# Streaming w_out for each block and giving its room to the gather rings

## What was changed

`w_out` is no longer held on chip. Its 8 chunks of 128 rows are loaded again in each block, by ScalarE's DMA queue, into tiles of the work area: six early, after the delta net, and two after the attention. The U ring has 9 slots and the V ring 8. The norm weights that were multiplied into `w_out` once are now multiplied in where the mixed rows are copied back transposed. The delta-net half of the output norm moves into the first attention step. The last key block's second running-sum product is left out, since nothing reads it. The expert query is computed from the transposed `h` rather than from the normalized `hn`: `norm2_w` is multiplied into `w_q` once in block 0 (eight ScalarE instructions of 128x2048), and the row factor `rh` is applied when the scores are copied. `hn` is still made for the U dot products. The pairs of attention semaphores become one each. `ranked` uses two products with broadcast operands over 2048 elements and a contiguous reduction in place of 16 small ones and a strided reduction.

```diff
-RU, RV, RC = 5, 4, 6
+RU, RV, RC = 9, 8, 6
...
-        w_out_t = sb("w_out_t", [P, KC * D])
...
+        w_out_c = [T(n, 2) for n in (14, 16, 18, 20, 0, 2, 12, 22)]
+        W_EARLY = 6
...
# sync engine, mix_tail
-                sp.wait_ge(uw_done, b + 1)
-                sp.wait_ge(og_done, b + 1)
+                sp.wait_ge(z_done, 2 * t1)
+                sp.dma_start(x_in, x_blk[b]).then_inc(xb_landed, 16)
+                sp.wait_ge(out_done, b + 1)
                 sp.dma_start(norm2b, norm2_w[0:1, :].to_broadcast([P, D])).then_inc(n2_landed, 16)
...
-                sp.wait_ge(mix_done, b + 1)
                 sp.dma_start(T(0, 4), d_subT.rearrange("p h k -> p (h k)")).then_inc(sub_in_b, 16)
...
# scalar engine, mixing
+            def w_out_load(k, landed):
+                act.dma_start(w_out_c[k], w_out[0][P * k:P * k + P, :]).then_inc(landed, 16)
...
+                act.drain()
+                a.activation(sq_gdn, hn_t[b % 2][:, 512:1024], ACT.Square).then_inc(o_squared, 1)
+                for k in range(W_EARLY - 1):
+                    w_out_load(k, wout_early)
...
+                    if j == 0:
+                        act.wait_ge(o_meaned, 3 * b + 1)
+                        seed(y12[:, 8:12], ms12[:, 8:12], o_seeded)
+                        w_out_load(W_EARLY - 1, wout_early)
...
+                act.wait_ge(pv_done, 2 * (t0 + b + 1))
+                for k in range(W_EARLY, KC):
+                    w_out_load(k, wout_late)
...
+                if b == 0:
+                    act.wait_ge(wq_landed, 16)
+                    for k in range(KC):
+                        a.activation(w_q_sb[:, k, :], w_q_sb[:, k, :], ACT.Copy, scale=vecs[:, R_N2 + k:R_N2 + k + 1])
+                act.wait_ge(h_turned, b + 1)
+                a.activation(hT[:, 0:512], bank(rr, 0), ACT.Copy).then_inc(hT_act, 1)
...
-                                 ACT.Copy).then_inc(sc_copied, 1)
+                                 ACT.Copy, scale=rh).then_inc(sc_copied, 1)
...
# vector engine, ranked
-                    for n in range(TOPK):
-                        v.scalar_tensor_tensor(hot[:, n, :, :], heads(rank, PH), float(n),
-                                               top_f[:, :, c, n:n + 1].to_broadcast([P, PH, TOPK]), ALU.is_equal, ALU.mult)
+                    v.tensor_tensor(hot, heads(rank, PH).unsqueeze(3).to_broadcast([P, PH, TOPK, TOPK]),
+                                    iota16[:, :].unsqueeze(1).unsqueeze(1).to_broadcast([P, PH, TOPK, TOPK]), ALU.is_equal)
                     dve.drain()
-                    v.tensor_reduce(e, hot.rearrange("p j h k -> p h k j"), AX.X, ALU.add)
+                    v.tensor_tensor(hot, hot, top_f[:, :, c, :].unsqueeze(2).to_broadcast([P, PH, TOPK, TOPK]), ALU.mult)
+                    dve.drain()
+                    v.tensor_reduce(e, hot, AX.X, ALU.add)
...
# tensor engine, mixing
                     if j < b:
                         scores(j + 1)
-                    for hg in range(2):
-                        pe.wait_ge(arg_done[hg], t + 1)
-                        mm(bank(rr, hg), rest[:, :], att_sp[hg], False, True).then_inc(rest_done[hg], 1)
+                        for hg in range(2):
+                            pe.wait_ge(arg_done, 2 * t + hg + 1)
+                            mm(bank(rr, hg), rest[:, :], att_sp[hg], False, True).then_inc(rest_done, 1)
...
+                pe.wait_ge(wout_early, 16 * W_EARLY * (b + 1))
                 for n in range(2):
                     for k in range(KC):
-                        last = mm(bank(zz, n), mixT[:, k * P:(k + 1) * P], w_out_sb[:, k, n * HALF:(n + 1) * HALF],
+                        if n == 0 and k == W_EARLY:
+                            pe.wait_ge(wout_late, 16 * (KC - W_EARLY) * (b + 1))
+                        last = mm(bank(zz, n), mixT[:, k * P:(k + 1) * P], w_out_c[k][:, n * HALF:(n + 1) * HALF],
                                   k == 0, k == KC - 1)
...
-                pe.wait_ge(hn_done, b + 1)
-                turn(rr[:, :], hn_t[b % 2], KC).then_inc(hn_turned, 1)
+                pe.wait_ge(h_done, b + 1)
+                turn(rr[:, :], h_sb, KC).then_inc(h_turned, 1)
```

More of the change, by code:

```diff
@@ L296, in hybrid_layer_kernel @@
         w_q_sb = w_q_t[:, :].rearrange("p (k n) -> p k n", k=KC)
-        w_out_sb = w_out_t[:, :].rearrange("p (k n) -> p k n", k=KC)
         def T(n, m=1):
@@ L311, in hybrid_layer_kernel @@
         att_l, att_sp, att_u = [T(W), T(W + 3)], [T(W + 1), T(W + 4)], [T(W + 2), T(W + 5)]
-        sq_att, sq_gdn = T(W + 6), T(W + 7)
+        sq_att, sq_gdn = gate, gk
+        w_out_c = [T(n, 2) for n in (14, 16, 18, 20, 0, 2, 12, 22)]
+        W_EARLY = 6
         mixT = T(W, 2)
         h_sb = T(W + 2, 2)
-        sq_h = T(W + 4, 2)
-        hnT = T(W + 6, 2)
-        norm2b = T(W + 8, 2)
+        norm2b = T(W + 4, 2)
+        hT = T(W + 6, 2)
         pqT = heads(T(W + 8, 4), 2 * PH)
@@ L323, in hybrid_layer_kernel @@
         cand_b = flat[:, :, 64:NCAND].rearrange("p h (i j) -> p h i j", i=12)
-        hot = T(W + 8, 4).rearrange("p (j h k) -> p j h k", h=PH, k=TOPK)
+        hot = T(W + 8, 4).rearrange("p (h k j) -> p h k j", h=PH, k=TOPK)
         state = state_t[:, :]
@@ L367, in hybrid_layer_kernel @@
                                                             sem("ab_stored"))
-        wq_landed, wout_landed, wout_scaled = sem("wq_landed"), sem("wout_landed"), sem("wout_scaled")
+        wq_landed, wout_early, wout_late = sem("wq_landed"), sem("wout_early"), sem("wout_late")
         gdn_landed = sem("gdn_landed")
@@ L384, in hybrid_layer_kernel @@
         vj_landed = [sem("vj_landed0"), sem("vj_landed1")]
[L385 to L393, removed]
+        z_done = sem("z_done")
+        l_done = sem("l_done")
+        sp_done = sem("sp_done")
+        z_used = sem("z_used")
+        later_done = sem("later_done")
+        arg_done = sem("arg_done")
+        rest_done = sem("rest_done")
+        w_done = sem("w_done")
+        pv_done = sem("pv_done")
         o_squared, o_meaned, o_seeded, mix_done = sem("o_squared"), sem("o_meaned"), sem("o_seeded"), sem("mix_done")
@@ L398, in hybrid_layer_kernel @@
                                                            sem("h_meaned"), sem("h_seeded"))
-        hn_done, hn_turned, hnT_act, hnT_dve = sem("hn_done"), sem("hn_turned"), sem("hnT_act"), sem("hnT_dve")
+        hn_done, h_turned, hT_act, hT_dve = sem("hn_done"), sem("h_turned"), sem("hT_act"), sem("hT_dve")
         pq_done, pq_copied, sub_in_b = sem("pq_done"), sem("pq_copied"), sem("sub_in_b")
@@ L412, in hybrid_layer_kernel @@
         n1w = vecs[:, 0:8]
-        R_OUT, R_CONV, R_GOUT, R_Q, R_K = 8, 12, 60, 61, 62
+        R_OUT, R_CONV, R_GOUT, R_Q, R_K, R_N2 = 8, 12, 60, 61, 62, 64
         row_loads = [(vec_rows[0:8, :], norm1_w[0].rearrange("(k p) -> k p", p=P)),
@@ L416, in hybrid_layer_kernel @@
                      (vec_rows[R_CONV:R_CONV + 48, :], gdn_conv_w[0].rearrange("k (c p) -> (k c) p", p=P)),
+                     (vec_rows[R_N2:R_N2 + 8, :], norm2_w[0].rearrange("(k p) -> k p", p=P)),
                      (vec_rows[R_GOUT:R_GOUT + 1, :], gdn_out_norm_w[0:1, :]),
@@ L508, in key_loads @@
                 if j >= 2:
-                    sp.wait_ge(z_done[0], t - 1)
-                    sp.wait_ge(z_done[1], t - 1)
+                    sp.wait_ge(z_done, 2 * (t - 1))
                 elif j == 1:
@@ L515, in key_loads @@
                 if j >= 2:
-                    sp.wait_ge(pv_done[0], t - 1)
-                    sp.wait_ge(pv_done[1], t - 1)
+                    sp.wait_ge(pv_done, 2 * (t - 1))
                 sp.dma_start(v_t[j % 2], d_v[b - j]).then_inc(vj_landed[j % 2], 16)
@@ L562, in _ @@
             mix_loads(0)
-            sp.dma_start(w_out_sb, w_out[0].rearrange("(k p) n -> p k n", p=P)).then_inc(wout_landed, 16)
             for n in range(2):
@@ L860, in mixing @@
                     for hg in range(2):
-                        act.wait_ge(z_done[hg], t + 1)
+                        act.wait_ge(z_done, 2 * t + hg + 1)
                         a.activation(att_l[hg], bank(zz, hg), ACT.Abs)
@@ L865, in mixing @@
                         act.drain()
-                        a.activation(att_l[hg], att_l[hg], ACT.Ln, bias=1.0).then_inc(l_done[hg], 1)
+                        a.activation(att_l[hg], att_l[hg], ACT.Ln, bias=1.0).then_inc(l_done, 1)
+                    if j == 0:
+                        act.wait_ge(o_meaned, 3 * b + 1)
+                        seed(y12[:, 8:12], ms12[:, 8:12], o_seeded)
+                        w_out_load(W_EARLY - 1, wout_early)
                     at("key", j)
                     for hg in range(2):
-                        act.wait_ge(arg_done[hg], t + 1)
@@ L870, in mixing @@
-                        a.activation(att_u[hg], att_u[hg], ACT.Exp).then_inc(w_done[hg], 1)
-                for hg in range(2):
-                    act.wait_ge(pv_done[hg], t0 + b + 1)
```

(106 more changed lines are left out.)

6 lines of the change are left out of this document (removed).

## The program it belongs to

```python
h = x + W_out[ SBattn || GatedDeltaNet ](rms_norm(x, norm1_w))

def peer_ffn(hn, w_q, sub_keys_1, sub_keys_2, u_table, v_table):   # hn = rms_norm(h, norm2_w)
    q = (ht @ w_q).reshape(t, 8, 256)
    s1 = jnp.einsum('thd,hkd->thk', q[..., :128], sub_keys_1)      # 128 keys each
    s2 = jnp.einsum('thd,hkd->thk', q[..., 128:], sub_keys_2)
    v1, i1 = lax.top_k(s1, 16)
    v2, i2 = lax.top_k(s2, 16)
    best, ci = lax.top_k(all 256 sums of v1 and v2, 16)
    experts = e1 * 128 + e2
    gates = jax.nn.softmax(best, axis=-1)
    act = gelu(einsum('thk,td->thk', u_table[experts], hn)) * gates
    return einsum('thk,thkd->td', act, v_table[experts])

y = h + peer_ffn(...)
```

## Baseline

| | before |
|---|---|
| time, median of three runs | 3867.11 us (3836.9 to 3869.75) |
| time of the profiled execution | 3839.98 us |
| its span | 3838.2 us |
| granted TensorE clock, mean | 0.744 |
| busy: TensorE, VectorE, GpSimd, ScalarE | 63%, 61%, 58%, 21% |
| moved by DMA | 1246.88 MB, mean 325 GB/s |

### Its profile

One profiled execution on the slowest core, in us unless ns is written; L12 is line 12 of the kernel. 1 busy time (PEld: TensorE's weight loads), 2 busy tenths in 40 slices (PEclk: granted clock), 3 DMA queues, 4 the chain that ended last, 5 costly groups with the idle time before them and its releaser, 6 DMA issues.

```text
span 3838.2 us, 46515 instructions
## 1 busy us (share of the span) xinstructions
PE 2414.6 (63%) x16225; PEld 1440.1 (38%) x16225; DVE 2336.9 (61%) x5647; ACT 811.0 (21%) x2256; POOL 2240.6 (58%) x2091
## 2 busy tenths in 40 slices
PE   7673636756747747757837756757763776344477
PEld 6553335534424525534514334534441434000011
DVE  4438798656686576656586586646666657644400
ACT  3210103312113113313112212322311331011122
POOL 1002554556766666556666676556665767777766
PEclk9886768867868868868857778868875887555555
DMA  8613768989989989989989999988996999999999
GB/s 251 244 70 120 260 212 294 368 291 339 357 335 343 349 325 382 367 302 357 353 326 328 356 344 356 381 301 315 351 362 254 342 357 381 338 409 409 408 376 377
DMA packets 390713, 1246.88 MB, mean 325 GB/s; under 512 B 43285, under 2 KB 98642, under 8 KB 381266
## 3 DMA queue, kind: packets, MB, share of 16 engines
q0 software_dynamic: 294912, 1073.87, 74.4%
q1 hardware_dynamic: 86354, 161.64, 11.8%
q10 hardware_dynamic: 9216, 8.39, 0.7%
HBM read 1202.82 MB, written 40.93 MB: 324 GB/s over the span
## 4 chain that ended last, share of the span: by engine, by line
PE 22%; POOL 22%; DVE 21%; DMA 19%; issue 9%; ACT 3%; DVEq 2%; ACTq 0%; SPq 0%; POOLq 0%
DMA v_ring<-in_peer_v,idxT 14%; PE zz L1390 13%; POOL v_ring L660 11%; POOL u_ring L645 11%; DVE u_ring L983 6%; PE va L1390 4%; PE rr L1390 3%; DMA u_ring<-in_peer_u,idx 3%; PE ox L1390 2%; DMA u_ring<-in_peer_v,idxT 2%; DVE work L1306 2%; DVE work L1303 1%; DVE work L1017 1%; PE rr L1394 1%; DMA work<-d_gate 0%
## 5 line engine op out<-in xcount | busy, mean ns | idle before, releaser
L645 POOL DMA_INDIRECT u_ring<-in_peer_u,idx x1024 | 1137.6, 1111 | 954.2 <-DVE work L1320 370.8
L983 DVE SCALAR_TENSOR_TENSOR u_ring<-u_ring,hn_t 128x1024 f32<-128x1024 f32 x1024 | 1224.9, 1221 | 501.5 <-DMA u_ring<-in_peer_u,idx 498.1
L660 POOL DMA_INDIRECT v_ring<-in_peer_v,idxT x954 | 1027.3, 1077 | 601.5 <-PE va L1390 367.1
L1390 PE MATMUL va<-v_ring,column 128*32 128x256 f32 x7632 | 776.0, 505 | 822.3 <-DMA v_ring<-in_peer_v,idxT 786.4
L1390 PEld LDWEIGHTS va<-v_ring,column 128*32 128x32 f32 x7632 | 188.9, 125 | 1337.9 <-DMA v_ring<-in_peer_v,idxT 1170.4
L1390 PE MATMUL zz<-work 128*128 128x256 f32 (+2 forms) x3008 | 615.6, 367 | 34.7 <-DVE work L1158 12.1
L1390 PEld LDWEIGHTS zz<-work 128*128 128x128 f32 (+1 forms) x3008 | 508.4, 212 | 175.3 <-issue 78.3
L726 ACT ACTIVATE column<-onehot,wT 128x32 f32<-128x32 f32 x1024 | 286.3, 314 | 939.7 <-PE va L1390 908.0
L1390 PE MATMUL zz<-w_out_t,work 128*128 128x512 f32 x256 | 132.1, 677 | 7.0 <-DVE work L1216 6.1
L1390 PE MATMUL zz<-work,w_q_t 128*128 128x128 f32 x1024 | 132.0, 292 | 4.2 <-DVE work L1232 4.2
L1390 PEld LDWEIGHTS zz<-work,w_q_t 128*128 128x128 f32 x1024 | 127.2, 206 | 16.5 <-issue 14.8
(11 more groups left out here) (246 smaller groups left out, 2613.9 us busy)
## 6 DMA issues: line engine op xcount, KB each, us to landing
work<-d_w SPq DMA_DIRECT2D x42, 1024.0 KB, 8.1
u_ring<-in_peer_u,idx POOLq DMA_INDIRECT x1024
v_ring<-in_peer_v,idxT POOLq DMA_INDIRECT x954
work<-d_kT SPq DMA_DIRECT2D x36, 256.0 KB, 7.0
work<-d_v SPq DMA_DIRECT2D x36, 256.0 KB, 6.3
work<-in_x SPq DMA_DIRECT2D x16, 512.0 KB, 6.0
work<-in_w_in SPq DMA_DIRECT2D x8, 1024.0 KB, 6.3
d_w<-work SPq DMA_DIRECT2D x8, 1024.0 KB, 7.5
```

Of the source, the lines that this page charges most:

```text
L645: g.indirect_dma_start(u_ring[:, n % RU, :], None, u_rows, bass.IndirectOffsetOnAxis(idx[b % 2][:, s:s + 1], 0)).then_inc(u_landed[n % RU] ...
L660: g.indirect_dma_start(v_row(n), None, v_rows, bass.IndirectOffsetOnAxis(idxT[b % 3][:, t:t + 1], 0)).then_inc(v_landed[slot] if slot < RV ...
L983: v.scalar_tensor_tensor(u_ring[:, m % RU, :], u_ring[:, m % RU, :], 1.0, hn_t[b % 2][:, :], ALU.mult, ALU.mult, accum_out=dots[:, s:s + 1 ...
L1390: return t_.matmul(out_, lhsT, rhs, start=start, stop=stop, skip_group_check=True)
```

## Timing with the edit

Run time went down by 6.0%.

| | before | after |
|---|---|---|
| time, median | 3858.12 us (3836.9 to 3869.75, 10 runs) | 3621.59 us (3613.17 to 3634.67, 10 runs) |
| ratio, 95% interval | | 0.9395, 0.9374 to 0.9416 |
| span of the profiled execution | 3838.2 us | 3617.1 us |
| busy: TensorE, VectorE, GpSimd, ScalarE | 63%, 61%, 58%, 21% | 65%, 64%, 63%, 23% |
| moved by DMA | 1246.88 MB, mean 325 GB/s | 1276.24 MB, mean 353 GB/s |

The kernel takes 6.05% less time.

The account below looks back on a forecast made before the run. Gathers of expert rows, issued late through too-short rings, were taken to bound the kernel from 341 to about 3350 us. 3867 - 114 (rings net of streaming) - 16 (chains) + 10 (w_q scaling) = 3747; predicted 3745 us, range 3660 to 3835.

Parts of the forecast that it names:

- the rings net of the streamed traffic: 341 to about 3350 us: longer rings with w_out streamed shorten the stretch to (2678 + 72) / 0.95 = 2895 us, 114 us less.
- shorter chains: Each block: last key's second product left out, output norm done earlier, hT turned before the norm; 2 us a block, about 16.
- scaling w_q: Block 0, on ScalarE: scaling w_q was estimated to cost up to 10 us.
- The prediction's main argument: 341 to about 3350 us: gathers hold the kernel; when a slot comes free, its row is still to be issued and fetched.
- DMA work taken as a fixed 2678 us: 341 to about 3350 us: the 3009 us hold 2678 us of DMA work and 331 us idle.
- the share it expected, 0.95: 341 to about 3350 us: longer rings might bring the DMA engines' busy share from 0.89 to 0.95.
- the small terms: Shorter chains in each block, about 16 us less, and the scaling of w_q in block 0, up to 10 us more.
- The rings' term: 341 to about 3350 us: nine U and eight V slots let gathers run ahead through bursts; share 0.89 to 0.95.
- The tail, which the prediction left as it was: From 3350 us on: already full of transfers, at share 1.03 and 406 GB/s, so no gain counted.
- The streamed traffic: w_out moved for each of eight blocks in place of once: 29.4 MB more, 72 us at 406 GB/s.
- The rival that the late chunks might stall the output product: Late w_out tiles stall the output product; the kernel takes about 3950 us; chance of slower by over 1%: 0.06.
- The other side: DMA engines near their limit at 0.89, or late w_out tiles stall: about 3950 us; slower by over 1%: 0.06.

## Afterwards

### Why the prediction had the direction and the cause, and too small a gain

The change takes w_out off the chip, streams it for each block, and gives its room to the gather rings (five U and four V slots become nine and eight). Measured, the kernel went from 3858.12 to 3621.59 us, a ratio of 0.9395 (0.9374 to 0.9416). The forecast was 3745 us, with a range of 3660 to 3835 us: 114 us less from the rings net of the streamed traffic, 16 us less from shorter chains, 10 us more from scaling w_q, 120 us less in all. The kernel lost 237 us, 117 us more than that.

**The main cause, as measured: the longer rings.** With nine and eight slots alone (w_out left out, no streaming), the kernel took 3593.7 us; the same kernel with five and four slots, its control, took 3859.8 us. So the rings gave 266 us. With the rings alone put back in the changed kernel, it took 3882.8 us, and nothing of the gain was left. The prediction's main argument, that rows are issued too late because the slots come free too late, was right: GpSimd's waits for a slot fell from 599 us (343 for V, 256 for U, 500 to 3350 us) to 304 us (177 and 127, 500 to 3150 us), and TensorE's weight loads waited 584 us for V rows where they had waited 823 us.

One part of this is open. In the mixing stretch (from the first gather to the last choice of experts) the granted TensorE clock, a mean of its two levels 0.5 and 1.0, was 0.77 before and 0.80 with the rings alone made longer, and TensorE was busy 1908 and 1833 us there with the same 12896 matmuls. The number of slots was all that differed from the control (clock 0.78), so the 266 us are the rings' in any case; but whether the higher clock is a part of the way to them or only follows wasn't tried. In the tail behind that stretch it doesn't set the time: 537 us at 0.58 with the rings alone made longer, and 539 us at 0.52 with the full change.

**The step that failed: DMA work taken as a fixed 2678 us, with the streamed bytes added in full on top.** The prediction multiplied a share of 0.89 by the 3009 us from 341 to 3350 us, called the product work, added 72 us for 29.4 MB more, and divided by the share it expected, 0.95. The share was met: 0.95 in the mixing stretch. That was in part luck, since the prediction derived 0.95 from nothing. The work was not fixed. Cut at the same events, the share times the length was 0.89 x 2945 = 2621 us before and 0.95 x 2740 = 2603 us after, although 29.4 MB more were moved in all. (The shares have two digits, so each product is good to about 15 us.) The queue lines say it without that rounding: the gathers' packets took 2856 us before and 2856 us in the control, 2792 us with long rings alone and 2767 us after, for the same 1073.87 MB. So in this kernel a packet's time in the record isn't a fixed amount of work for its bytes; what shortens it wasn't tried. The rows before had given a sign of it: 406 GB/s at a share of 1.03 are 394 GB/s for a full share in the steady stretch, against 332 / 0.89 = 373 in the stretch with the bursts. After the change the mixing stretch came to 367 / 0.95 = 386.

A sum by bytes would have come nearer, but too far to the other side in both terms. The 3009 us held 332 GB/s x 3009 us = 999 MB. At the steady rate and the forecast share, 0.95 x 394 = 374 GB/s, they take 2671 us, 338 us less, and the 29.4 MB add 79 us; with the small terms that estimate is 3867 - 338 + 79 - 6 = 3602 us. The steady rate is a bound that the mixing stretch did not reach.

**The rings' term by itself.** Without traffic the prediction's formula gives 2678 / 0.95 = 2819 us, 190 us less than 3009 us; the rings gave 266 us, 76 us more. In the profiled executions of before and of the long rings alone, cut at the same events, the formula gives 0.89 x 2945 / 0.95 = 2759 us for the mixing stretch, 186 us less; it came to 2712 us, 233 us less. These 47 us (good to some 20) are the packet time that was not fixed. The tail, which the prediction left as it was, went from 552 to 537 us; the last block's V rows use both rings, 17 slots in place of nine. The head was 3 us longer. Of the rest of the 76 us, about 20 are no step of the prediction: the profiled execution of the kernel before was 18 us faster than its median, so that the profiles show 245 us of the 266.

**The streamed traffic was half as dear as summed: 76 us forecast (72 / 0.95), about 38 us measured.** With w_out cut to an eighth from the second block on (25.7 MB less), the kernel took 3588.6 us, 33 us less than the change; scaled by bytes to 29.4 MB this is 38 us. ScalarE's queue did show the transfers' full time: 62 us of packet time went with the 25.7 MB. But the gathers' own packets then took 13 us more (2780 in place of 2767 us), which leaves 49 us, and the profiled span fell by 39. So the larger part of what was not paid is again packet time that is no fixed work, and about 10 us are idle transfer time. The rival that the late chunks might stall the output product did not come about: the chunks landed in a median of 7.7 us and no wait in the profile is put down to them.

**The small terms.** What is left for the shorter chains, the other form of `ranked` and the scaling of w_q together is -237 + 266 - 38, about -9 us, where -16 + 10 = -6 us had been forecast. This is a difference of measured medians, not a run of its own, and each of them is good to some 10 us, so it can't be told from nothing; the agreement with -6 shows neither term. It fits the kernel with short rings and all the rest, which was 23 us slower than before (15 to 30), if the streaming costs as much there: 38 - 9 = 29. So the 117 us beyond the forecast are 76 from the rings, 38 from the traffic and 3 from here. The scaling of w_q, put at up to 10 us, shows no cost: its eight instructions kept ScalarE busy for 16 us, and yet the stretch up to the first gather took 341 us before and 338 us after.

```profile
L896 ACT ACTIVATE w_q_t<-w_q_t,vecs x8: 1998/2004/2017, 244.8 to 258.1; 128x2048 f32<-128x2048 f32 x8
```

This row gives the shortest, median and longest in ns and the first and last start in us. In `ranked`, the 256 small instructions (53.1 us) and 16 strided reductions of 3605 ns (57.7 us) became 48 instructions of about 2.29 us (110 us in all), which is no gain.

**The other side.** That the DMA engines were near their limit at 0.89 was the strongest way to 3950 us. It was refuted by the run with the slots alone changed: 0.95 and 361 GB/s in the mixing stretch, against 0.89 and 330 in the control. The trace before could have told it: among the slices of 50 us of its mixing, some reach 1.02 and 400 GB/s.

```profile
2100.00:2150.00 50.00, 41.82 (x282) 22.71 (x281) 34.88 (x58) 19.67 (x42) 36.17 (x34) 0.90 1.02 400
```

Two slices of the kernel after:

```profile
900.00:950.00 50.00, 34.82 (x200) 16.56 (x199) 25.44 (x48) 8.44 (x29) 32.76 (x31) 0.72 1.03 410
...
1050.00:1100.00 50.00, 26.11 (x205) 15.90 (x206) 41.24 (x75) 8.36 (x28) 35.70 (x32) 0.71 0.85 316
```

The first shows gathers at the rate of the steady tail in the midst of mixing; the second, with 0.85 and 316 GB/s, that some idle time stays even with the longer rings.

The Trainium skill, in Perfetto Trace Analysis, section Optimization Strategy, says that consistent bubbles, the same gap again and again on the engine that should be saturated, can mean that there isn't enough on-chip room for the next tile, and names the buffer count. The remedy agrees with this case: the DMA share of the mixing stretch rose from 0.89 to 0.95 when only the number of slots was changed. That the gaps were all alike isn't shown here.

### What to carry to other kernels

In this kernel the transfers were at 0.9 of their time, and both sides of a ring waited: the issuer for slots, the consumers for rows. Room on chip was then worth more as ring slots than as a resident weight that can be streamed: 32 KB in each partition gave 266 us, and the streaming cost about 38. Look for these two waits before you give up a resident weight. Don't take busy share times length as fixed work. Sum the bytes at the rate of the stretch and at that of a steady stretch of the same kernel, and treat the second as a bound.

When one engine issues for two rings in turn, lengthen both. With five U and eight V slots the kernel took 3794.2 us and with nine and four 3805.0, against 3882.8 with five and four: either ring alone gave about a third (89 and 78 us) of the 261 us that both give.

### What the runs showed that was not expected

- The same gather bytes took less packet time with longer rings: 2856 us before, 2792 us with long rings alone. Why the packets are shorter was not tried. With short rings, the streaming and the shorter chains it was 0.735 x 3890.4 = 2859 us, and with short rings and the same things left out as beside the long rings 2856 us, so it goes with the rings.
- With both rings longer, loads of a block's delta net land later. VectorE's waits for the load of `gate`, the last of a block's delta-net loads, went from 38.5 to 58.0 us in all; they were 56.9 us with long rings alone, 37.6 us with the short rings put back, and 41.2 and 39.3 us with one ring long. The load's median time to landing went from 5.2 us before to 8.8 us after, and was 7.9 us with long rings alone. It doesn't hold for every load: that of a key block's values (`d_v`) took 6.3 us in both. The rows of that wait, first of the kernel before, then of the kernel after:

```profile
DVE sm L1096 <- DMA work<-d_gate: 38.5, 4, 11.0
```

```profile
DVE sm L1113 <- DMA work<-d_gate: 58.0, 4, 17.9
```

- The gain of both rings is more than the sum of the two alone: 261 us together, 89 and 78 us singly.
- With the rings longer, GpSimd stands a little more for want of the next experts: in the windows of the waits above, it waited 41 us for their choice before and 62 us after.
